# Expert row gathers in blocks of four instead of strictly in turn

**Trace summary.** The page is one execution under the profiler, slowest core; times in us unless marked ns, Lnnn a source line. Parts: engine busy times, 40 slices in busy tenths (PEclk is TensorE's granted clock), DMA queues, the critical chain, the costliest instruction groups (busy, mean ns, idle before and its releaser), DMA issues.

```text
span 2414.2 us, 23973 instructions
## 1 busy us (share of the span) xinstructions
PE 1831.9 (76%) x4875; PEld 857.6 (36%) x4875; DVE 1210.3 (50%) x3148; ACT 513.5 (21%) x1223; POOL 1313.5 (54%) x1301
## 2 busy tenths in 40 slices
PE   8699999689557677776877677776777777677766
PEld 1155554327223333333333333333333333234322
DVE  1122322304275465646665556655655666567663
ACT  0021231211011212112221222212131122222221
POOL 2000000000077777777777777777777667766775
PEclk9899899895689899998999889988998888998999
DMA  9910000101689999999999989999989988978897
GB/s 364 360 63 18 26 9 15 46 24 34 239 316 340 344 350 335 331 336 366 339 349 347 335 324 329 363 342 347 344 309 337 340 302 322 336 280 291 302 341 271
DMA packets 193842, 649.86 MB, mean 269 GB/s; under 512 B 22589, under 2 KB 29855, under 8 KB 192752
## 3 DMA queue, kind: packets, MB, share of 16 engines
q0 software_dynamic: 156672, 570.49, 65.3%
q1 hardware_dynamic: 36328, 76.50, 8.7%
q10 hardware_dynamic: 792, 2.32, 0.3%
HBM read 641.44 MB, written 8.25 MB: 269 GB/s over the span
## 4 chain that ended last, share of the span: by engine, by line
PE 24%; POOL 17%; issue 12%; DMA 9%; ACT 5%; DVE 4%; POOLq 0%; DVEq 0%; ACTq 0%; SPq 0%
PE ps_y L1703 17%; POOL u_rows L1365 9%; DMA v_rows<-in_peer_v_dram,v_idx 9%; POOL v_rows L1365 8%; PE ps_r L1683 5%; ACT L1439 1%; ACT L1429 1%; DVE u_rows L1515 1%; PE ps_r L1694 1%; ACT wt_diag L1444 1%; PE ps_r L1688 1%; ACT qT L1431 1%; ACT q L1429 1%; DVE key_scores_w L1523 0%; DMA subkeys<-in_peer_subkeys_dram 0%
## 5 line engine op out<-in xcount | busy, mean ns | idle before, releaser
L1703 PE MATMUL ps_y<-v_rows,wt_diag 128*128 128x512 f32 x2176 | 1093.8, 650 | 363.1 <-DMA v_rows<-in_peer_v_dram,v_idx 226.6
L1703 PEld LDWEIGHTS ps_y<-v_rows,wt_diag 128*128 128x128 f32 x2176 | 427.5, 207 | 1004.9 <-issue 978.1
L1515 DVE CUSTOM_DVE_ANT_0 u_rows<-u_rows,h_cur 128x1024 f32<-128x1024 f32 x544 | 639.2, 1225 | 203.1 <-DMA u_rows<-in_peer_u_dram,u_idx 173.8
L1365 POOL DMA_INDIRECT u_rows<-in_peer_u_dram,u_idx x544 | 599.9, 1103 | 258.6 <-issue 149.8
L1365 POOL DMA_INDIRECT v_rows<-in_peer_v_dram,v_idx x544 | 625.5, 1150 | 168.0 <-issue 150.4
L421 PE MATMUL ps_z<-w_in,hT 128*128 128x512 f32 (+5 forms) x560 | 235.3, 576 | 13.5 <-DVE hT L570 13.5
L1518 DVE TENSOR_TENSOR wts<-act_val,expert_gate 128x8 f32<-128x8 f32 x64 | 10.8, 169 | 393.3 <-ACT act_val L1439 393.3
L666 POOL TENSOR_TENSOR z_cc_ch<-z_cc_ch 128x256 f32<-128x256 f32 (+1 forms) x5 | 3.6, 723 | 352.8 <-DVE z_cc_ch L607 352.8
L1444 ACT ACTIVATE wt_diag<-ident,wts 128x128 f32<-128x128 f32 x544 | 166.3, 388 | 32.3 <-DVE wts L1518 31.9
L1683 PE MATMUL ps_r<-wq,hT_next 128*128 (+1 forms) x640 | 150.4, 390 | 7.2 <-ACT hT_next L1424 7.2
L421 PEld LDWEIGHTS ps_z<-w_in,hT 128*128 128x128 f32 (+1 forms) x560 | 97.4, 178 | 130.5 <-issue 106.6
(11 more groups left out here) (343 smaller groups left out, 1331.9 us busy)
## 6 DMA issues: line engine op xcount, KB each, us to landing
ada_ring<-in_ada_w_dram SPq DMA_DIRECT2D x12, 2048.0 KB
u_rows<-in_peer_u_dram,u_idx POOLq DMA_INDIRECT x544, 6.3
v_rows<-in_peer_v_dram,v_idx POOLq DMA_INDIRECT x544, 6.3
wq<-in_peer_wq_dram SPq DMA_DIRECT2D x4, 2048.0 KB, 18.3
w_in<-in_w_in_dram SPq DMA_DIRECT2D x4, 1668.0 KB, 11.3
w_in<-in_w_in_dram SPq DMA_DIRECT2D x2, 3336.0 KB, 16.0
w_out<-in_w_out_dram SPq DMA_DIRECT2D x1, 4096.0 KB, 17.8
swa_scores<-in_x_prompt_dram SPq DMA_DIRECT2D x4, 512.0 KB, 3.3
```

The lines of the kernel that those rows point to most:

```text
L1365: g.indirect_dma_start(rows[:, j, :], None, table, bass.IndirectOffsetOnAxis(where[:, j:j + 1], 0))\
L1515: v.tensor_tensor_reduce(u_rows[:, j, :], u_rows[:, j, :], h_cur[:, :], 1.0, 0.0, ALU.mult, ALU.add, dots[:, par, j:j + 1]).then_inc(s["u_ ...
L1703: mm = nc.tensor.matmul(ps_y[:, c * 512:(c + 1) * 512], diag[:, par, j, :], v_rows[:, j, c * 512:(c + 1) * 512], start=(first and j == 0), ...
```

**Starting point.**

| what | value |
|---|---|
| time, median of 3 runs | 2427.16 us (2422.28 to 2428.02) |
| the profiled execution: its time, its span | 2415.93 us, 2414.2 us |
| busy, of the span | PE 76%, POOL 54%, DVE 50%, PEld 36%, ACT 21% |
| u gather on POOL, x544 | 599.9 us busy, 1103 ns mean |
| v gather on POOL, x544 | 625.5 us busy, 1150 ns mean |
| dot product on DVE, x544 | 639.2 us busy, 1225 ns mean |
| weighted sum on PE (four matmuls per v row), x2176 | 1093.8 us busy |
| POOL, waiting for a dot product before a gather, 700 us to the end | 58.9 us in 34 times |

**Task.**

```python
def peer_ffn(h, wq, subkeys, u_tab, v_tab):
    ...
        q = (xb @ wq).reshape(PEER_BLOCK, PEER_HEADS, 2, PEER_DKEY // 2)
        s = jnp.einsum('thpd,pkd->thpk', q, subkeys).astype(jnp.float32)
        s1, i1 = lax.top_k(s[:, :, 0], PEER_TOPK)
        s2, i2 = lax.top_k(s[:, :, 1], PEER_TOPK)
        ...
        top_s, sel = lax.top_k(cand, PEER_TOPK)
        idx = jnp.take_along_axis(cidx, sel, axis=-1)
        g = jax.nn.softmax(top_s, axis=-1)
        u = u_tab[idx]
        act = jax.nn.gelu(jnp.einsum('thkd,td->thk', u, xb).astype(jnp.float32))
        vv = v_tab[idx]
        return jnp.einsum('thk,thkd->td', (g * act).astype(vv.dtype), vv)
```

**Modification.** A step of POOL still issues the same sixteen gathers into the same buffers with the same waits, but in the order u0 to u3, v0 to v3, u4 to u7, v4 to v7, where it was u0, v0, u1, v1 and so on. The first eight u gathers and the last eight v gathers of the stage, which stand alone, are as before.

```diff
                     stage(u_idx, u_src, s["u_staged"], s["u_used"], i, par, first)
                     stage(v_idx, v_src, s["v_staged"], s["v_used"], i - 1, 1 - par, first or (isinstance(i, int) and i == 2))
-                    for j in range(NB):
-                        gather(u_rows, U, u_idx[:, par], u_in, s["u_used"], i, j)
-                        gather(v_rows, V, v_idx[:, 1 - par], v_in, s["v_used"], i - 1, j, first)
+                    for half in range(0, NB, NB // 2):
+                        for j in range(half, half + NB // 2):
+                            gather(u_rows, U, u_idx[:, par], u_in, s["u_used"], i, j)
+                        for j in range(half, half + NB // 2):
+                            gather(v_rows, V, v_idx[:, 1 - par], v_in, s["v_used"], i - 1, j, first)
```

**Effect.** The edit cost 1.5% of the run time.

The change took 2459.59 us in the median (2451.3 to 2463.93, 9 runs) against 2424.45 us before (2415.23 to 2432.42, 10 runs): ratio 1.0147, 95% interval 1.0128 to 1.0167. That is about 35 us slower, and 17 us above the forecast of 2442 us, inside its range. The profiled execution took 2449.78 us, with a span of 2448.0 us.

A forecast was written before the change was run, and what follows sets the result against it. The prediction took the gathers (DMA and POOL) to bound the steady stretch. Of 32 to 74 us of PE delay over 32 pairs it counted 15 us as exposed loss, and forecast 2442 us, range 2405 to 2485.

The forecast's parts named there:

- That the gathers bound the stage, and only POOL's waits can move: Steady stretch: DMA engines 95% busy, POOL hardly rests; no gather removed, so only waits of 1 to 4 us can change.
- The loop through the last v row: Last v row, PE's query product, ACT's gelu, dot products freeing u0: about 20 us against a step of 26, binding in some pairs.
- The delay of 1.0 to 2.3 us per pair: PE on v4 to v7: ends 3.0 us after v7 instead of 2.0, plus 1.3 us for a slow row.
- The share of it that is exposed: PE's delay over 32 pairs: 32 to 74 us if fully exposed, about a third, 15 us, counted.
- The rival: POOL's gathers: fewer collisions with dot products, 1 us less per pair, no exposed delay, about 2395 us; chance of faster 0.25.

**Why the prediction had the direction right and the size wrong.**

**The main cause.** The change put the gathers of v4 to v7 last in a step, as a block. PE then finishes the odd group (the second of the two groups that stand between two query products) later after its last row has landed, 3.8 us instead of 2.7 in the mean of 32 such groups, and everything that stands behind PE's next query product moves with it: ACT's gelu, the weights, the first top 16, the dot product that reads u0. POOL, which makes a gather every 1.24 us when nothing disturbs it and is the engine that paces the stage, has to wait for that u0: its waits for DVE and PE went from 104.6 to 129.4 us, of a span that grew by 33.8, and the time between its gathers grew at the starts of steps alone, by 26 us. That a late PE alone does this was measured by itself: with the order of before and two matmuls of no use ahead of each query product, which then starts 1.7 us later after the last row, the kernel took 2467.1 us (ratio 1.0206). Two runs show that the place of this block is what counts. With blocks in the first half of the step only, the kernel took 2423.5 us, as before (ratio 1.0009); with blocks in the second half only, 2478.3 us (1.0237). A third turns the sign: with the same blocks but v4 to v7 ahead of u4 to u7, it took 2368.5 us, 2% less than before the change; POOL's waits for DVE and PE fell to 72.4 us there, but about half of that gain is POOL's being busy for less, 1286.6 us against 1313.5, for a reason that was not tried.

**That the gathers bound the stage, and only POOL's waits can move: right for this change.** The busy time of POOL's gathers changed by 6 us of 1225; the span grew by 34. In other orders that time moves too: it fell by 20 us with v4 to v7 ahead of u4 to u7.

**The loop through the last v row: right.** The loop runs from the landing of the odd group's last v row over PE's query product, ACT's gelu and the dot products to the u0 that POOL waits for. It was said to bind in some pairs of groups and just miss in others. In the old order of gathers, one added PE matmul before the query product of each pair (0.9 us later) cost 15 us in all, two (1.7 us later) cost 50 us. A loop with slack in some pairs behaves so.

**The delay of 1.0 to 2.3 us per pair: right, at its lower end.** It was worked out as four rows of 1.96 us against landings 1.6 us apart, and 1.3 us for a slow row after the gap. Measured: PE ended the odd group 1.1 us later after the landing of v7 in the mean, with v4 at 2.6 us (2.0 before). In the three earlier tiles of 128 tokens the rows landed 1.85 us apart, so by the same sum bunching alone would add about 0.3 us there and the slow row more (v4 took 2.7 us, 2.0 before); the delay grew by 1.0 us, from 2.8 to 3.7 (rounded). In the six pairs of the last tile that hold two query products the rows landed 1.4 us apart, all four ran at 1.9 to 2.0 us, and it still grew by 1.3 us, from 2.6 to 3.9.

**The share of it that is exposed: this step failed.** The prediction counted about a third of the 32 to 74 us, 15 us, "since many pairs have slack and DMA has work queued". The loss was 35 us, and 1.1 us in 32 pairs is also 35 us: as much as all of the mean delay, so neither slack nor queued transfers hid any of it in the sum. That the two numbers agree is partly chance, since the loss does not lie where the mean says. In the profiled executions, two pairs just behind the borders of tiles lost 15 us (10 of them in slower gathers) and the eight pairs of the last tile another 15, while the 22 other pairs, each about 0.7 us later in the mean, lost some 3 us together: there the slack that was counted on was real. The delay is uneven too. It was up to 5.5 us in single pairs of the earlier tiles, and once 9.6 us at the border to the last tile (5.6 there before). The runs with one and two added matmuls show that a longer delay costs more than in proportion, so unequal delays should cost more than equal ones of the same mean. Read between these two runs, an even delay of 1.1 us would be worth some 24 us. That the unevenness makes up the other third of the loss is argued, not shown: it stays open why the change cost 36 us where one added matmul, which put the query product just as late in POOL's step, cost 15.

**The rival, that bursts of dot products collide with fewer gathers and the kernel gets faster by 1 us a pair: wrong for this order.** The collisions moved from the v gathers (1150 to 1075 ns in the mean) to the u gathers (1103 to 1188 ns) and hardly changed in sum. With v4 to v7 ahead of u4 to u7, where no delay was exposed, the gathers did cost less, 1205.6 us against 1225.4, and the kernel took 2368.5 us, below the 2395 us that this rival gave.

**The clock.** The mean granted clock fell from 0.891 to 0.859, which might look like the cause. It isn't by itself: the order with v4 to v7 ahead of u4 to u7 had 0.857 and was the fastest of all, and blocks in the first half only had 0.865 and lost nothing. It may count in rows v4 and v5, just ahead of the query product: two matmuls of no use in PE's gap before them brought the change to 2442.9 us (1.0096). But v4 went only from 2.6 to 2.3 us and PE's delay from 3.8 to 3.7, and POOL's waits did not fall (133.7 us against 129.4), so how the filler helped is not shown. The Trainium skill, "TensorE: Matmul & The Clock Gate", section "HAM oscillation — how this bites in real kernels", describes the same pattern, a PE that waits for DMA, falls to the lower clock and starts its next work cold. The traces agree where idle times of 3.5 to 5.8 us stood before a block of four rows that took 8.8 to 9.6 us, the granted clock at 0.5 (1.2 GHz) in a part of it, and 7.48 us after 0.46 us, at a granted clock of 1.00. The match is loose: in other pairs of the change v4 took 2.0 us after 3.4 us of idle time, and 3.7 us after 2.3.

**What to carry to other kernels.**

When two streams of transfers share one queue, ask which transfer ends the step of the slowest consumer, and what hangs on that consumer's end. Put its transfers early and the stream with slack last; here, against the rows strictly in turn, the block of v rows ahead of the last u rows saved 49 us, about half of it by shorter waits, and the same block last cost 35 us. Before counting a delay as mostly hidden, add a known delay to that engine, once and twice: the two costs show both the slack and how steep the loss is behind it.

**What the runs showed of the hardware.**

- While DVE ran the dot products (two fp32 operands in SBUF, 1.22 us each), single gathers took POOL 1.96 to 1.99 us instead of 0.94, but not all: of 221 gathers after the change that lay wholly in the time of dot products, 127 took over 1.9 us and 41 under 1.0. At the start of a step, all three with a dot product running:

```profile
1208.06 1.96 POOL L1365 DMA_INDIRECT u_rows<-in_peer_u_dram,u_idx  x1 [0.30 <-issue]
1210.33 1.98 POOL L1365 DMA_INDIRECT u_rows<-in_peer_u_dram,u_idx  x1 [0.30 <-issue]
1212.61 0.94 POOL L1365 DMA_INDIRECT u_rows<-in_peer_u_dram,u_idx  x1 [0.30 <-PE ps_y L1705]
```

  The Trainium skill, "SBUF — State Buffer", section "Who interferes with whom", says that a DVE instruction with two SBUF inputs contends with a GpSimd instruction that reads SBUF. The 127 slow gathers fit; the 41 quick ones are not explained by it, and that this is the mechanism was not tried.
- A lower mean granted clock on PE went with the fastest kernel (0.857, 2368.5 us) as well as with a slow one (0.859, 2459.6 us), so the mean clock alone does not tell the time here.
